# Splitting and scoring the second head one chunk sooner in a one-core decoder layer

**Profile.** One profiled execution on the slowest core, in us unless ns is written; L12 is line 12 of the kernel. 1 busy time (PEld: TensorE's weight loads), 2 busy tenths in 40 slices (PEclk: granted clock), 3 DMA queues, 4 the chain that ended last, 5 costly groups with the idle time before them and its releaser, 6 DMA issues.

```text
span 861.3 us, 17342 instructions
## 1 busy us (share of the span) xinstructions
PE 846.9 (98%) x6943; PEld 839.6 (97%) x6943; DVE 552.2 (64%) x1146; ACT 392.8 (46%) x895; POOL 60.4 (7%) x114
## 2 busy tenths in 40 slices
PE   8999999999999999999999999999999999999994
PEld 8999999999999999999999999999999999999994
DVE  4656775796579577757875796678888443333334
ACT  4746435533553464245435524543463444433343
POOL 2000100201010001002000101010001000000000
PEclk9999999999999999999999999999999999999998
DMA  8476357436644662575375337534759534433425
GB/s 283 135 168 152 95 138 166 118 93 166 157 108 105 179 139 83 144 179 118 96 171 155 96 112 204 134 99 126 189 152 302 151 96 126 118 114 108 134 79 198
DMA packets 222089, 122.47 MB, mean 142 GB/s; under 512 B 25105, under 2 KB 214881, under 8 KB 221985
## 3 DMA queue, kind: packets, MB, share of 16 engines
q1 hardware_dynamic: 217400, 113.86, 49.5%
q0 software_dynamic: 4608, 7.50, 2.6%
HBM read 106.59 MB, written 15.20 MB: 141 GB/s over the span
## 4 chain that ended last, share of the span: by engine, by line
PE 98%; ACT 1%; DVE 0%; issue 0%; ACTq 0%; DVEq 0%
PE pj L612 82%; PE ps_t L644 3%; PE pj L638 3%; PE ps_m L644 1%; PE ps_s L659 1%; PE ps_o L687 1%; PE ps_s L657 1%; PE ps_o L685 1%; PE ps_s L612 1%; PE ps_t L704 1%; PE ps_o L612 1%; PE ps_s L704 1%; PE pj L573 1%; PE ps_s L553 1%; PE ps_t L573 0%; PE ps_s L573 0%
## 5 line engine op out<-in xcount | busy, mean ns | idle before, releaser
L612 PE MATMUL pj<-mov_hi,w_hi 128*128 128x260 f32 x1952 | 402.8, 288 | 1.1 <-DVE w_lo L1229 1.1
L612 PE MATMUL pj<-mov_hi,w_lo 128*128 128x260 f32 x1952 | 393.1, 283 | 0.0
L612 PE MATMUL pj<-mov_lo,w_hi 128*128 128x260 f32 x1952 | 392.4, 283 | 0.0
L612 PEld LDWEIGHTS pj<-mov_hi,w_hi 128*128 128x128 f32 x1952 | 300.8, 189 | 2.2 <-issue 1.5
L612 PEld LDWEIGHTS pj<-mov_lo,w_hi 128*128 128x128 f32 x1952 | 301.2, 189 | 0.0
L612 PEld LDWEIGHTS pj<-mov_hi,w_lo 128*128 128x128 f32 x1952 | 301.0, 189 | 0.0
L1201 DVE TENSOR_TENSOR w_lo<-w_raw,w_hi 128x640 fp32r<-128x640 f32 (+1 forms) x188 | 162.6, 865 | 151.5 <-ACT w_hi L823 149.7
L823 ACT ACTIVATE w_hi<-w_raw 128x640 fp32r<-128x640 f32 (+1 forms) x188 | 145.0, 772 | 220.5 <-PE pj L612 205.9
L883 ACT ACTIVATE pt_hi<-ps_t 128x128 fp32r<-128x128 f32 (+1 forms) x64 | 26.2, 436 | 82.2 <-PE ps_t L644 79.9
L1290 DVE TENSOR_TENSOR pt_lo<-ps_t,pt_hi 128x128 fp32r<-128x128 f32 (+1 forms) x64 | 29.7, 486 | 46.0 <-ACT pt_hi L883 45.9
L1239 DVE SCALAR_TENSOR_TENSOR arena<-pj,rstd_bc 128x260 f32<-128x260 f32 (+2 forms) x104 | 36.9, 399 | 12.9 <-PE pj L612 11.4
(11 more groups left out here) (219 smaller groups left out, 836.4 us busy)
## 6 DMA issues: line engine op xcount, KB each, us to landing
w_raw<-in_w_in SPq DMA_DIRECT2D x96, 320.0 KB, 3.6
w_raw<-in_w_in SPq DMA_DIRECT2D x48, 384.0 KB, 4.3
arena<-in_cache_k_win SPq DMA_DIRECT2D x16, 384.0 KB
arena<-in_cache_v_win SPq DMA_DIRECT2D x16, 384.0 KB
w_raw<-in_w_out SPq DMA_DIRECT2D x16, 384.0 KB, 3.5
w_raw<-in_w_out SPq DMA_DIRECT2D x16, 320.0 KB, 3.1
arena<-in_cache_k_win SPq DMA_DIRECT2D x8, 512.0 KB
arena<-in_cache_v_win SPq DMA_DIRECT2D x8, 512.0 KB
```

The lines of the kernel that those rows point to most:

```text
L612: mm = pe.matmul(dst[h][:, 0:HT], w, m[:, k, HT * h:HT * h + HT], start=(k == 0 and i == 0), stop=(c == 2 and k == KT - 1 and i == 2))
```

**Starting point.**

| what | value |
|---|---|
| median of three runs | 862.1 us (860.48 to 862.34) |
| the profiled execution | 863.14 us, span 861.3 us |
| granted TensorE clock, mean | 0.995 |
| TensorE matmul (PE) busy | 846.9 us, 98% of the span |
| VectorE (DVE) busy | 552.2 us, 64% |
| ScalarE (ACT) busy | 392.8 us, 46% |
| PE in the chain that ended last | 98% of the span |
| all waits of PE on others, from the view of waits | 1.2, 1.1 and 0.5 us, once each |

**Reference program.**

```python
h = rms_norm(x, norm_g)
u, gp, q, k, v, ga = split(h @ w_in)            # 2048 x 6144
for each head:                                   # 16 heads, two per pair
    s = q @ k.T * HEAD_DIM ** -0.5 + bias        # ALiBi and the windows
    a = softmax(s) @ v                           # three patterns combined
x = x + concat(pool_branch * silu(gp), a * silu(ga)) @ w_out
y = rms_norm(x, final_norm_g)
```

**Change tried.** Two numbers of `USUAL` change. In pairs one to seven the second head's q and k are split in chunk 11 instead of 12 (`qk_hi` on ScalarE in `early`, `qk_lo` on VectorE in `late`), and everything that is counted from `s[1]` (scores, bias, exponentials, reciprocals, turning, splits, the product with v, the head's output) comes one chunk sooner. `FINAL` has these two numbers already, with its q and k copies moved behind the weight split in that chunk, and some small work moved ahead.

```diff
-USUAL = Plan(qk=(7, 12), s=(8, 13), kn=13, ur=15, kq=(17, 18, 19), ex=20, ns=20, pt=22,
+USUAL = Plan(qk=(7, 11), s=(8, 12), kn=13, ur=15, kq=(17, 18, 19), ex=20, ns=20, pt=22,
              vm=(20, 21, 21), vr=(22, 23), av=24, pick=25, mix=(19, 21), gate=20)
 FINAL = Plan(qk=(7, 11), s=(8, 12), kn=20, ur=19, kq=(8, 9, 10), ex=12, ns=17, pt=19,
              vm=(13, 14, 14), vr=(18, 20), av=20, pick=21, mix=(17, 18), gate=19)
```

**Outcome.** The kernel needs nearly the same time, 0.17% more.

The changed kernel took 863.10 us (median of 20 runs, 861.81 to 864.54), the kernel before 861.71 us (20 runs, 860.32 to 863.79). The ratio is 1.0017 with a 95% interval of 1.0010 to 1.0023: slower, by 1.4 us. The profiled execution took 863.45 us, its span 861.7 us, at a mean granted clock of 0.996.

A forecast was written before the change was run, and what follows sets the result against it. The prediction took TensorE as the bound (98% of the chain), with no work removed; a stall of a tenth or two at most in each of seven pairs, 0 to 1.4 us in all, gave 862.5 us, between 861.0 and 864.2.

The forecast's parts named there:

- No gain to be had: Whole kernel: same work one chunk sooner shortens nothing; TensorE's three waits total only 2.8 us; faster by over 0.2% given 0.05.
- The path to the low half: Chunks 11 and 12, ScalarE then VectorE: first head's second unit's low part done at about 310.3, where it ended at 307.28.
- The moment of need: TensorE turning the third unit behind chunk 12, at 310.47: slack falls from 3.2 us to about 0.1 or 0.2.
- Everything later has its chunk of slack: Second head's turns, splits and product with v: still a chunk of 3.6 to 4.4 us between maker and user.
- the strongest rival: Behind chunk 12: semaphore delays and instruction gaps make seven stalls 0.4 us each, about 865 us; slower by over 0.2%: 0.15.

**Why the prediction was nearly right, and which step was off.**

The forecast was 862.5 us, between 861.0 and 864.2, most likely within 0.2% with no measurable change, with 0.05 for faster and 0.15 for slower. The kernel took 863.10 us against 861.71, ratio 1.0017 (1.0010 to 1.0023): inside the range and within 0.2%, but a measurable loss. The forecast started from 862.1 us, the median of the three runs then at hand, and so foresaw 0.4 us more where 1.4 us came. That 862.5 lies only 0.6 us from 863.10 is in part the luck of a start that was 0.4 us high.

**The main cause.** The kernel became 1.4 us slower because TensorE waits some 0.2 us behind chunk 12 in each of pairs one to seven. It is to turn the third unit of the first head's softmax weights into a bank from which VectorE must first have made the low half of the second unit. VectorE makes that low half late, because in chunk 11 it now waits for ScalarE's copies of the second head's q and k and then makes their low halves. With that one low half made ahead of the u tile's eviction, all else as changed, the wait was gone from the trace in all seven pairs (the four turns took 0.44 us again, and not up to 0.63), and 1.20 of the 1.47 us that the traces show for the stretch from the first to the eighth pair came back (the time was 862.23 us, ratio 1.0004, interval 0.9995 to 1.0014). With nothing but the splits of q and k moved to chunk 11, the loss was there: 863.29 us, and 1.31 of the 1.47 us in the trace. One more subtraction on VectorE ahead of the low half, which delays it by 0.61 us, made it 867.1 us; added to the kernel before, whose low half comes earlier, it made 861.87 us against 861.66.

**No gain to be had: right.** The prediction said that TensorE bounds the stretch and waits for others only 2.8 us in the whole span, so that work done sooner shortens nothing. Scores, softmax and the product with v all came a chunk sooner, and no microsecond came of it.

**The path to the low half: right at its end, by two misses that cancelled.** The prediction's sum of ScalarE's copies (1.82 us), the weight split, the low parts of q and k, the reciprocal, the u tile and the low half gave 310.3 in the clock of the old trace. In the changed trace it ended at 309.84, where everything runs 0.48 us sooner (the turns of the third unit stand at 309.99 instead of 310.47 in the chain), so at 310.32. On the way VectorE's weight split began 0.13 us later than summed (305.51 + 0.48 = 305.99, not 305.86), as ScalarE's own split had moved by 1.96 us (303.26 to 304.74 + 0.48) and not by the 1.82; and from there to the end VectorE took 4.33 us, not the 4.44 of the sum, as an instruction's row can begin before the one ahead of it ends (308.49 + 0.16 is 308.65, the next begins at 308.57). ScalarE and VectorE took the instructions in program order. The Trainium skill, Perfetto Trace Analysis, in its section on the TensorE instruction, calls these two engines strict first in, first out. The trace agrees: the matmuls of the u tile were done at 305.36, and its eviction began at 308.57, behind the low k and a reciprocal, as the program has them.

**The moment of need: off, and this was the step.** For the fourth pair, in the times of the old trace, the prediction took 310.47, where the turns begin in the chain, and found 0.1 to 0.2 us of slack, "just enough, or a stall of a tenth or two". The first thing that waits is the turns' weight load, and it began at 310.21, 0.26 us sooner; and from the end of the low half to that load another 0.12 us pass. So the sum should have been 310.3 + 0.12 - 310.21 = 0.2 us of stall per pair, 1.4 us for seven: the upper end of the 0 to 1.4 us that was given, and what was measured. The 0.12 us was read in the changed kernel's trace; the start of the load alone, which the old trace shows, makes 0.1 us per pair, some 0.6 us in all. Even with that, a small loss and not no change was the likeliest case.

**Everything later has its chunk of slack: right.** With the low half moved ahead, 0.27 us of the traces' 1.47 stay, and with the splits alone moved it is 0.16 us less than with all steps moved. So some 0.2 to 0.3 us, in all seven pairs together, go with the steps that follow the splits, more than the 0.01 us by which such stretches of two traces differed where nothing was lost. That may be the order of turns and scores on TensorE; the cause stays open, and the timed runs cannot resolve it.

**The larger loss that was named as the strongest rival**, stalls of 0.4 us from semaphore delays and gaps between instructions and so 865 us, did not come about: the delay behind the low half was 0.12 us, and the turns were lengthened by 0.14 us in pair one and by 0.18 or 0.19 us in the other six.

**What to carry to other kernels.**

Where the engine that bounds a kernel waits for almost nothing, as here, moving the work of its helpers sooner has next to nothing to gain and can cost. Ask what now stands in front of the next small thing that the bound engine needs, in the queue of each helper engine, and add the path up from the rows. Compare its end with the start of the weight load of the matmul that needs it, not with the matmul, and add the time from the maker's end to the start of that load (0.12 us here). When a piece of work is moved ahead, move what is urgent ahead of it as well: here a low half of 0.55 us put before an eviction of 0.82 us.

**What the runs showed that was not expected.**

**A wait of TensorE that the views do not call a wait.** In the changed kernel the seven stalls of 0.2 us are in no row of waits, and not in TensorE's idle time either: span less busy time is 14.4 us before (861.3 - 846.9) and 14.5 us after (861.7 - 847.2). They show only as idle time of the weight loads (0.17 us in the fourth pair, put down to issue) and as 0.63 in place of 0.44 us in the chain. The Trainium skill, Perfetto Trace Analysis, section Tensor Engine Instruction (MATMUL, LD_WEIGHTS), says that the profiler works out a matmul's end from its size and does not observe it. That fits the rows here. In the kernel before, where nothing stalls, the last matmuls of the chunk are shown up to 310.47, 0.16 us past the start of the turns:

```profile
310.07 0.40 PE L612 MATMUL pj<-mov_hi,w_lo 128*128 128x260 f32 x2
310.31 0.60 PE L644 MATMUL ps_t<-tab,arena 128*128 128x128 f32 x4
```

In the changed kernel the stall about fills this overlap, and no gap is left to see:

```profile
309.60 0.40 PE L612 MATMUL pj<-mov_hi,w_lo 128*128 128x260 f32 x2
309.99 0.63 PE L644 MATMUL ps_t<-tab,arena 128*128 128x128 f32 x4
```

When the added subtraction had made the stall longer, the view of waits named it, but with 0.60 of the 0.78 us for which the weight loads stood idle. The row of that load puts its wait down to ScalarE's scaled third unit, which had ended 0.55 us before the load; the low half had ended 0.11 us before it (310.88 and 310.99).

**One microsecond of chance at the start.** The two profiled executions run the same program up to pair one's chunk 11 and are level up to 13.9 us. Then, in the chain of the kernel before, come

```profile
14.75 1.30 PE pj L612 x6
16.05 0.84 PE pj L573 x4
```

and in the changed kernel

```profile
14.68 0.72 PE pj L612 x6
15.40 0.44 PE pj L573 x4
```

The same six matmuls and four turns take nearly twice as long in the first: its TensorE goes on at about half of the later pace up to 16.89 us, the other one up to some 14.7 us, and by pair one's chunk 12 the difference is 1.08 us. In the traces of the four experiments the faster pace came between some 12.8 and 14.7 us. The granted clock reads 1.00 in both stretches, so it does not tell the two paces apart, and what sets the moment is not shown. It is nearly as large as the effect studied, and may be a part of the spread of single runs (861.81 to 864.54 us for the changed kernel). A stretch of the trace between two marks behind it (555.55 against 554.08 us) told the effect far better than the two spans (861.7 against 861.3 us).
